# The differential stage's input split without its norm, and the norm's factor applied later

### What does this kernel compute?

```python
def rmsnorm(x, g):
    return x * rsqrt(mean(x * x, axis=-1) + 1e-6) * g

x = x + mla_mixer(rmsnorm(x, attn_norm_g[0]), ...)
x = x + conv_ffn(rmsnorm(x, ffn_norm_g[0]), ...)          # first feed-forward layer
h = rmsnorm(x, attn_norm_g[1])
q, k, v = split(h @ w_qkv)                                # 8 heads, each 2 x 64 wide for q and k, 128 for v
q, k = [concat([apply_rope(z[..., :16], cos, sin), z[..., 16:]]) for z in (q, k)]
a = softmax(q1 @ k1.T / 8) - lam * softmax(q2 @ k2.T / 8)
x = x + (rmsnorm(a @ v) * (1 - lam_init)) @ w_o
x = x + conv_ffn(rmsnorm(x, ffn_norm_g[1]), ...)
return rmsnorm(x, final_norm_g)
```

### What does the change do?

The attention stage's input is split as `gain * x`, without the factor. For tiles 0 to 5 this is done while the feed-forward layer's last group of products still runs; the last tile's addition and the rest of the split move into the attention stage. The squares of whole tiles are summed meanwhile (three additions on GpSimd, four on VectorE), TensorE sums them over the partitions in the middle of Q0 and spreads the factor in the middle of K1. The factor then multiplies the sine and cosine tables once, in place, which scales every K and Q, and it is the per-partition scale of the turned values in `take_turned_v` and `low_v`: there one instruction over four tiles becomes four instructions over one tile each. The first head's five projections go to four different PSUM places instead of one. In both feed-forward layers the buffers of the split input are laid out in another order, and one load of the layer's end waits for a later product.

```diff
+def unscaled_high(act, u, k):
+    act.activation(u.hh[:, k, :], u.x[:, k, :], ACT.Copy, scale=u.gain(k)).then_inc(u.hi_ready, 1)
+
+def unscaled_low(dve, u, k):
+    dve.wait_ge(u.hi_ready, k + 1)
+    dve.scalar_tensor_tensor(u.hl[:, k, :], u.x[:, k, :], u.gain(k), u.hh[:, k, :].bitcast(F32),
+                             ALU.mult, ALU.subtract).then_inc(u.lo_done, 1)
+
+def unscaled_square(act, u, k):
+    need(act, u.nm.sq_added, k - len(u.places))
+    act.activation(u.place(k), u.x[:, k, :], ACT.Square).then_inc(u.nm.sq_ready, 1)
+
+def unscaled_add(eng, u, n):
+    eng.wait_ge(u.nm.sq_ready, n + 1)
+    if n == 1:
+        ins = eng.tensor_tensor(u.total, u.place(0), u.place(1), ALU.add)
+    else:
+        eng.wait_ge(u.nm.sq_added, n - 1)
+        ins = eng.tensor_tensor(u.total, u.total, u.place(n), ALU.add)
+    ins.then_inc(u.nm.sq_added, 1)
...
@@ feed-forward layer, load of the second group of the down-projection
-            sp.wait_ge(prod, product_no(PAIRS - 1, "P6"))
+            sp.wait_ge(prod, product_no(PAIRS - 1, "P5"))
             load_y(1, 1)
-            sp.wait_ge(prod, product_no(PAIRS - 1, "P5"))
...
@@ feed-forward layer, ScalarE
+            if unscaled:
+                for k in range(KT - 1):
+                    act.wait_ge(acc_added, ADDS * (GROUPS - 1) + 2 * k + 2)
+                    unscaled_high(act, unscaled, k)
+                    if k == 0:
+                        ahead.split_high(act, last_use)
+                    if 0 < k < KT - 2:
+                        unscaled_square(act, unscaled, k - 1)
+                return
...
@@ feed-forward layer, GpSimd, VectorE, TensorE
+                ahead.split_low(pool)
+                for n in range(1, unscaled.EARLY_ADDS):
+                    unscaled_add(pool, unscaled, n)
+                return
...
+                    if end and m > 0:
+                        unscaled_low(dve, unscaled, m - 1)
...
+            if unscaled:
+                return
             norm_sum_halves(pe, out_norm, ones, 2 * KT - 2, 2 * KT - 1)
...
@@ attention stage, ScalarE
-                act.activation(v_hi[:, tiles, :], proj_ps[:].rearrange("p (k m) -> p k m", m=P),
-                               ACT.Copy).then_inc(v_hi_done, 1)
+                for t in range(tiles.start, tiles.stop):
+                    mm = act.activation(v_hi[:, t, :], proj_ps[:, t % 4 * P:(t % 4 + 1) * P], ACT.Copy,
+                                        scale=nm.stat[:, t:t + 1])
+                mm.then_inc(v_hi_done, 1)
...
-            for k, half in nm.steps:
-                norm_high(act, nm, k, half)
...
+            for half in range(2):
+                cols = slice(half * HALF, (half + 1) * HALF)
+                act.wait_ge(unscaled.last_added, half + 1)
+                act.activation(hh[:, KT - 1, cols], x[:, KT - 1, cols], ACT.Copy,
+                               scale=unscaled.gain(KT - 1)).then_inc(unscaled.last_hi, 1)
+            for k in range(KT - 3, KT):
+                unscaled_square(act, unscaled, k)
+            split_high(act, first_v, 0)
+            take(0, K0)
+            take(0, Q0, DIFF_SCALE)
+            norm_root(act, nm)
+            for half in range(2):
+                cols = slice(half * HALF, (half + 1) * HALF)
+                act.wait_ge(nm.spread, half + 1)
+                act.activation(factor[:, cols], s_ps[1][:, cols], ACT.Copy).then_inc(factor_done, 1)
+            take(0, K1)
             high_parts(0, 0, K0)
-            take(0, K1)
...
@@ attention stage, GpSimd
-            norm_pool(pool, nm, lambda: split_low(pool, first_v, 0))
-            pool.wait_ge(tables_loaded, 32)
+            split_low(pool, first_v, 0)
+            pool.wait_ge(cosine_scaled, 1)
             by_cosine(0, K0)
             by_cosine(0, Q0)
+            pool.wait_ge(cosine_scaled, 2)
             by_cosine(0, K1)
...
@@ attention stage, VectorE
-                dve.tensor_tensor(v_lo[:, tiles, :], proj_ps[:].rearrange("p (k m) -> p k m", m=P),
-                                  v_hi[:, tiles, :].bitcast(F32), ALU.subtract).then_inc(proj_taken, 1)
+                for t in range(tiles.start, tiles.stop):
+                    mm = dve.scalar_tensor_tensor(v_lo[:, t, :], proj_ps[:, t % 4 * P:(t % 4 + 1) * P], nm.stat[:, t:t + 1],
+                                                  v_hi[:, t, :].bitcast(F32), ALU.mult, ALU.subtract)
+                mm.then_inc(proj_taken, 1)
...
-            norm_dve(dve, nm)
+            for half in range(2):
+                cols = slice(half * HALF, (half + 1) * HALF)
+                dve.tensor_tensor(x[:, KT - 1, cols], x[:, KT - 1, cols], pending[half], ALU.add) \
+                   .then_inc(unscaled.last_added, 1)
+            for half in range(2):
+                cols = slice(half * HALF, (half + 1) * HALF)
+                for k in (KT - 2, KT - 1):
+                    if k == KT - 1:
+                        dve.wait_ge(unscaled.last_hi, half + 1)
+                    dve.scalar_tensor_tensor(hl[:, k, cols], x[:, k, cols], unscaled.gain(k), hh[:, k, cols].bitcast(F32),
+                                             ALU.mult, ALU.subtract).then_inc(unscaled.late_lo, 1)
+            for n in range(unscaled.EARLY_ADDS, KT):
+                unscaled_add(dve, unscaled, n)
+            norm_mean(dve, nm)
+            norm_rstd(dve, nm)
+
+            def scale_tables(half):
+                cols = slice(half * HALF, (half + 1) * HALF)
+                for table, scaled in ((cosine, cosine_scaled), (sine, sine_scaled)):
+                    dve.tensor_tensor(table[:, cols], table[:, cols], factor[:, cols], ALU.mult).then_inc(scaled, 1)
...
+            shuffle(0, K0)
+            shuffle(0, Q0)
             dve.wait_ge(tables_loaded, 32)
+            dve.wait_ge(factor_done, 1)
+            scale_tables(0)
+            dve.wait_ge(sine_scaled, 1)
             for use in (K0, Q0):
-                shuffle(0, use)
                 rotate(0, use)
+            dve.wait_ge(factor_done, 2)
+            scale_tables(1)
             low_key(0, 0, K0)
             shuffle(0, K1)
+            dve.wait_ge(sine_scaled, 2)
             rotate(0, K1)
             low_key(0, 0, K1)
...
@@ attention stage, TensorE
-            norm_spread(pe, nm, cst[:, C_IDENT:C_IDENT + P])
             project(0, K0, wkv, 0)
-            project(0, Q0, wq, 0)
-            project(0, K1, wkv, 0)
+            project(0, Q0, wq, 0, lambda: norm_sum(pe, nm, ones, KT - 1))
+            project(0, K1, wkv, 0, lambda: norm_spread(pe, nm, cst[:, C_IDENT:C_IDENT + P]))
             project(0, V0, first_v, 0)
             project(0, V1, first_v, 0)
```

More of the change, by code:

```diff
@@ L288, in norm_spread, with __init__, squares_in, place @@
                 mm.then_inc(nm.spread, 1)
+class Unscaled:
+    EARLY_LOWS, EARLY_ADDS = KT - 2, 4
+    def __init__(self, nm, sem, x, hh, hl, gain):
+        self.nm, self.x, self.hh, self.hl, self.gain = nm, x, hh, hl, gain
+        self.hi_ready = sem("unscaled_hi")
+        self.lo_done = sem("unscaled_lo")
+        self.last_added, self.last_hi, self.late_lo = sem("last_added"), sem("last_hi"), sem("late_lo")
+    def squares_in(self, space, more):
+        self.total = space[:, 0, :]
+        self.places = [space[:, 1, :], space[:, 2, :], more[:, 0, :], more[:, 1, :], more[:, 2, :]]
+    def place(self, k):
+        return self.places[k % len(self.places)]
+def unscaled_high(act, u, k):
[15 more added lines that the diff above has]
+    ins.then_inc(u.nm.sq_added, 1)
 def norm_wait(pe, nm, k, half):
@@ L642 @@
 PAIRS = FT
+HIGH_AT = {B11: 0, B21: 1, B22: 2, T3: 6, T2: 8, T1: 9, T4: 12}
+LOW_AT = {B22: 3, B11: 4, B21: 5, T3: 7, T2: 10, T1: 11, T4: 13}
 def product_no(p, name):
@@ L752, in split_low, with ffn_phase @@
         split_low(pool, self.blocks.plain[0], 0)
-def ffn_phase(nc, layer, x, x_out, x_dram, y_dram, up_dram, down_dram, vecs, cst, ones, nm, out_norm, blocks, spaces, ahead):
+def ffn_phase(nc, layer, x, x_out, x_dram, y_dram, up_dram, down_dram, vecs, cst, ones, nm, out_norm, unscaled, blocks, spaces,
+              ahead):
     tag = f"ffn{layer}_"
@@ L763, in sem @@
             return nc.alloc_semaphore(name=tag + name)
-        b_hi = at("b_hi", [P, 7, 4, HALF], F32R, HX_HI_AT)
-        b_lo = at("b_lo", [P, 7, 4, HALF], F32R, HX_LO_AT)
+        blocks_of_x = at("b", [P, 14, 4, HALF], F32R, HX_AT)
+        b_hi = {t: blocks_of_x[:, place] for t, place in HIGH_AT.items()}
+        b_lo = {t: blocks_of_x[:, place] for t, place in LOW_AT.items()}
         parts = at("parts", [P, 3, HALF], F32, PARTS_AT)
@@ L787, in ffn_phase @@
         down_a = at("down_raw", [P, 2, KT, P], F32, X_IN_AT + 24 * KB)
-        down_a_hi, down_a_lo = at("down_hi", [P, 2, KT, P], F32R, HX_HI_AT), at("down_lo", [P, 2, KT, P], F32R, HX_HI_AT + 8 * KB)
+        down_a_hi, down_a_lo = [at("down" + part, [P, 2, KT, P], F32R, HX_AT + 8 * KB * place[B22])
+                                for part, place in (("_hi", HIGH_AT), ("_lo", LOW_AT))]
```

(87 more changed lines are left out.)

### What does the profiler show before the change?

How to read it: one execution, slowest core, us unless ns; L and a number is a source line. 1 busy time by engine, 2 the same in 40 slices (tenths; PEclk the granted TensorE clock), 3 DMA queues, 4 the chain that set the end, 5 groups by cost and what they waited for, 6 DMA issues and landing times. The chain is left out here.

```text
span 2849.6 us, 40261 instructions
## 1 busy us (share of the span) xinstructions
PE 2733.4 (96%) x13708; PEld 2300.8 (81%) x13708; DVE 1775.3 (62%) x2481; ACT 1355.8 (48%) x2102; POOL 1454.9 (51%) x1119
## 2 busy tenths in 40 slices
PE   8899999999989999999989999998898999999998
PEld 6788888877778888788878888887786888887886
DVE  6577777773655454555578888888527544555555
ACT  5577777763444444411246665666424444442112
POOL 2355555542587777544543333332236877774443
PEclk9999999999999999999999999999999999999998
DMA  3000000003122222523020000000421221225221
GB/s 138 23 11 10 7 7 7 17 1 137 70 89 73 81 88 88 199 89 112 21 113 23 31 30 31 30 23 26 160 96 45 89 82 73 88 88 207 89 88 59
DMA packets 54395, 195.37 MB, mean 69 GB/s; under 512 B 6544, under 2 KB 9872, under 8 KB 53776
## 3 DMA queue, kind: packets, MB, share of 16 engines
q1 hardware_dynamic: 54288, 193.95, 18.7%
HBM read 148.84 MB, written 45.09 MB: 68 GB/s over the span
## 5 line engine op out<-in xcount | busy, mean ns | idle before, releaser
L1209 PE MATMUL ffn_ps<-ffn_b_hi,weights_hi 128*128 128x512 f32 x704 | 278.7, 396 | 18.9 <-POOL weights_lo L720 10.1
L1210 PE MATMUL ffn_ps<-ffn_b_lo,weights_hi 128*128 128x512 f32 x704 | 276.8, 393 | 0.0
L1211 PE MATMUL ffn_ps<-ffn_b_hi,weights_lo 128*128 128x512 f32 x704 | 276.7, 393 | 0.0
L360 POOL TENSOR_TENSOR weights_lo<-weights_raw,weights_hi 128x1024 fp32r<-128x1024 f32 (+2 forms) x65 | 127.3, 1963 | 215.9 <-ACT weights_hi L355 215.8
L1100 POOL TENSOR_TENSOR ffn_y_lo<-ffn_y_raw,ffn_y_hi 128x1024 fp32r<-128x1024 f32 x44 | 108.9, 2497 | 231.1 <-ACT ffn_y_hi L1030 231.1
L720 POOL TENSOR_TENSOR up_local_lo<-up_sums,up_local_hi 128x512 fp32r<-128x512 f32 x126 | 171.2, 1361 | 97.0 <-ACT up_local_hi L715 97.0
L2301 ACT ACTIVATE dif_p<-dif_s,dif_neg_max 128x1024 f32<-128x1024 f32 x128 | 142.1, 1113 | 121.4 <-DVE dif_neg_max L2488 111.1
L1209 PE MATMUL ffn_ps<-ffn_b_hi,up_local_hi 128*128 128x512 f32 x504 | 196.3, 389 | 0.0
L1210 PE MATMUL ffn_ps<-ffn_b_lo,up_local_hi 128*128 128x512 f32 x504 | 196.1, 389 | 0.0
L1211 PE MATMUL ffn_ps<-ffn_b_hi,up_local_lo 128*128 128x512 f32 x504 | 196.0, 389 | 0.0
L1030 ACT ACTIVATE ffn_y_hi<-ffn_y_raw 128x1024 fp32r<-128x1024 f32 x44 | 44.2, 1051 | 315.0 <-PE ffn_ps L1211 315.0
(11 more groups left out here) (353 smaller groups left out, 8506.5 us busy)
## 6 DMA issues: line engine op xcount, KB each, us to landing
weights_raw<-in_up SPq DMA_DIRECT2D x44, 512.0 KB, 3.7
up_raw<-in_up SPq DMA_DIRECT2D x44, 512.0 KB, 4.2
ffn_products<-ffn_conv SPq DMA_DIRECT2D x44, 512.0 KB, 2.7
ffn_y_raw<-ffn_products SPq DMA_DIRECT2D x44, 512.0 KB, 4.0
ffn_down_raw<-in_down SPq DMA_DIRECT2D x24, 512.0 KB, 6.1
weights_raw<-in_diff_qkv SPq DMA_DIRECT2D x23, 512.0 KB, 3.5
weights_raw<-in_down SPq DMA_DIRECT2D x20, 512.0 KB, 6.0
x_spill<-x_in SPq DMA_DIRECT2D x16, 512.0 KB, 3.8
```

What stands on the lines that cost most here:

```text
L360: pool.tensor_tensor(w.lo[:], w.raw[:], w.hi[:].bitcast(F32), ALU.subtract).then_inc(w.lo_done, 1)
L1209: pe.matmul(out, hi, x_hi, start=start, stop=False, skip_group_check=True)
L1210: pe.matmul(out, hi, x_lo, start=False, stop=False, skip_group_check=True)
L1211: return pe.matmul(out, lo, x_hi, start=False, stop=stop, skip_group_check=True)
```

### What were the times without the change?

| what | value |
|---|---|
| time, median of 3 runs | 2861.57 us (2858.95 to 2864.34) |
| the profiled execution, its own time | 2851.65 us |
| its span | 2849.6 us |
| TensorE products (PE) busy | 2733.4 us, 96% |
| VectorE (DVE) busy | 1775.3 us, 62% |
| GpSimd (POOL) busy | 1454.9 us, 51% |
| ScalarE (ACT) busy | 1355.8 us, 48% |
| mean granted TensorE clock | 0.984 |

### What was predicted before the run?

TensorE was taken to bound the kernel nearly everywhere (2733 of 2850 us busy). A hand-over gain of 10.5 us less about 5 us lost over the heads made it 5.5 to 6 us faster: 2855.5 us, range 2848.5 to 2862.

### Did it help?

Run time stayed within half a per cent, up by 0.17%.

The changed kernel takes 2867.44 us (median of 12 runs, 2860.76 to 2869.94), the kernel before 2862.63 us beside it (12 runs, 2858.79 to 2865.08): ratio 1.0017, 95% interval 1.001 to 1.0025. It is 4.8 us slower. The two profiled executions lie further apart, at 2866.66 and 2851.65 us, because the first profile of the kernel before caught an unusually short execution; a second one took 2862.43 us.

The account below looks back on a forecast made before the run.

Parts of the forecast that it names:

- After the change K0 can start about 1 us after the last product. I estimate K0, Q0 and half of K1 at 14 us: Hand-over from feed-forward layer to attention: early K0 start and 14 us of products bring the factor near 1443 us.
- the 10.5 us: Forecast gain at the hand-over from feed-forward layer to attention: first scores start near 1461 us, about 10.5 us earlier.
- That chain stays: Hand-over, from VectorE turning K0 to scores: 17.2 us remain; four table products add about 2.8, early shuffles remove 1.8.
- The first turn costs 0.5 us a head: Every head, first set of turned values: four pieces of 128 columns cost TensorE 0.5 us more per head.
- The second about 0.2, since the next projection starts just behind it: Every head, second set of turned values: the four small pieces cost about 0.2 us more per head.
- The other side that I named: Heads: small pieces cost nearly twice as much, 16 us in all, giving about 2867 us; chance of slower 0.14.

### Why was the prediction wrong?

**The main cause of the measured outcome.** The change is 4.8 us slower because every head now takes its transposed values in four instructions of 128 columns per set instead of one of 512. TensorE needs the one PSUM bank between the two sets and waits 1.58 us for it instead of 0.60: 0.98 us more in each of the heads 1 to 6, 5.9 us in all, about as much in slot 3 of the first head (8.35 us in the changed kernel, 7.49 with one instruction per set put back), and 0.69 us in slot 4 of the last. With these instructions alone put into the kernel before, it took 2867.94 us against 2861.01; with them alone taken out of the changed kernel, 2858.51 against 2867.43. The other half of the change, the shorter hand-over between feed-forward layer and attention, gave back too little: 2.6 and 4.0 us in two pairs of traces, less 2.15 us in the first slot behind it.

The account, from one pair of traces of one chip (a slot is measured from its first score product to the next slot's): hand-over 47.3 to 43.3 us, first slot 7.25 to 9.40, slot 3 of six heads +5.9, slots 3 and 4 of the first head +1.7, the first slot of head 1 -0.4, slot 4 of the last head +0.7. That sums to +6.0 us; the medians of that session differ by 6.4. Slots that differ as much between executions of one kernel are left out (slot 0 of head 4, 8.27 and 9.91 us in the kernel before; slot 5 of the last head, 8.16 and 12.55), so the near agreement proves less than the two runs that add and remove the small instructions. The new order of the split input's buffers and the load that waits longer were not tried alone. The last product of the first feed-forward layer ended at 1424 to 1430 us in the traces without the change and at 1428 to 1430 in those with it, which shows no cost of theirs there. Behind the heads, from the last slot's first scores to the end, the traces took 838 to 840 us without the change and 839 to 843 with it, so a cost of a few us there is not excluded.

**"After the change K0 can start about 1 us after the last product. I estimate K0, Q0 and half of K1 at 14 us": the step that failed.** With 1.5 us of waiting for the square sum and 3 us for sum and spread that adds up to 19.5 us, and I forecast the factor near 1443 us, 19 us after the end of the last feed-forward product (the 47.5 us of the hand-over before count from that end too, 1424.07, not from the product's start). In two traces of the changed kernel it came after 26.4 and 24.8 us. K0 started after 4.7 us, and the products of K0, Q0 and half of K1 took 17.1 and 16.4 us. The sum was waited for 0.93 and 0.03 us, less than forecast, but only because K0 was late. Two things were missing.

- VectorE was taken to leave the feed-forward layer with TensorE. A low part of 1024 columns takes 1.27 us alone. Beside GpSimd's additions three of them took 2.2 to 2.4 us each, VectorE ended 3.6 us after the last product, and K0 started 4.7 us after it. With GpSimd's additions cut to one column, the same passes took 1.27 us and K0 started after 1.41 us. The Trainium skill, page "SBUF — State Buffer", section "Who interferes with whom", says that a VectorE instruction with two SBUF inputs contends with a GpSimd instruction that reads SBUF, and it calls the shared port pair an exclusive lock. The trace agrees: a pass that began at 1426.78 us, beside an addition that ended at 1428.12, ended at 1429.20, 1.08 us behind it, and VectorE's additions from PSUM, with one SBUF input, kept 0.68 us each beside the same addition. The square sum paid for the same thing a second time: one of VectorE's four additions of squares took 3.23 us instead of 1.22, beside GpSimd's low part of a weight tile, and ended 1.08 us behind that. This one was seen in the traces of the changed kernel and of the run with GpSimd's additions cut, and not tried alone.
- TensorE's clock was taken as full once the long norm was gone. It was not, after the waits that remained. In the first trace K0 ran at a granted clock of 0.57 in its first microseconds and the end of Q0 at 0.51; in the second K0 ran at 0.50 for 5.5 us. The two losses stand in for each other: when K0 started 3.3 us earlier, TensorE waited 2.55 us for the square sum, the next 7 us ran at 0.56, and the kernel was no faster (2867.64 us). Only with all seven additions of squares cut to one column, so that neither of the two waits was left (4.7 us at K0 and the one for the sum), did the clock stay at 1.00 there: K0, Q0 and half of K1 took 13.7 us, the factor came after 18.8 us, the scores 37.2 us after the last product, and the kernel took 2860.25 us. So the 10.5 us were what this order of work allows when the square sum costs nothing: the 14 us were right for a full clock, and what was put too low was VectorE's work beside GpSimd and what the clock costs behind the waits for it.

**"That chain stays", 18.2 us from the factor at the tables to the first scores:** right. It took 18.45 us in the changed kernel (1454.45 to 1472.90).

**The first slot was left out of the sum.** The projections now end 4.66 us before the first scores, which wait for the keys. The first scores behind that wait ran at a clock of 0.50, where those of the kernel before ran at 1.00 after 0.61 us of waiting, and the first slot took 2.15 us longer in both pairs of traces.

**"The first turn costs 0.5 us a head" (the first of the two transposed sets): mis-sized by half.** The place was right, and that TensorE waits there already. But I gave 0.25 us more to each set of four on each engine, from no row, and it was 0.54 on ScalarE and 0.44 on VectorE, one behind the other: 0.98 us. On ScalarE the pieces start (1.14 - 0.37) / 3 = 0.26 us apart, with 0.37 us for one piece, on VectorE (1.13 - 0.34) / 3 = 0.26 us, and the last has to end too. An estimate was at hand: the Trainium skill, page "VectorE: DVE Perf Modes", section "The TRN2 errata — SBUF-src ops pay a fixed extra latency per instruction", gives 172 + N cycles at 1.2 GHz for ScalarE and 120 + N at 0.96 GHz for VectorE from PSUM, 0.25 and 0.26 us for 128 columns. The trace agrees with that as the distance of two starts, 0.26 us on both; one piece itself lasted 0.37 and 0.34 us.

**"The second about 0.2, since the next projection starts just behind it":** wrong in the safe direction. TensorE does wait 0.38 us there now, but the distance from slot 4 to slot 5 of heads 1 to 6 changed by less than 0.05 us: the probability transposes just before no longer wait (0.24 us before) and start 0.40 us earlier in the slot, so in head 3 the projection starts 3.52 us into the slot, where it started after 3.53.

**The other side that I named** was the small pieces at twice their price, 2 us a head, with 2867 us. The time is that by luck: the pieces cost about 1 us a head, and the hand-over gave a quarter to two fifths of its 10.5 us.

### What carries over to other kernels?

Cutting one eviction of 512 columns into four of 128 with a scale cost 0.54 us on ScalarE and 0.44 us on VectorE here, and where a bank waits for both, one behind the other, the sum is paid every time round; look for a place where the scale can ride on an instruction that is not in the loop's tightest turn-around. Work moved under a busy stage must be costed beside its neighbours there, and what is taken off the front of a stage can come back as a wait and a slower clock behind it: trace what TensorE does next before booking the gain.

### What did the runs show that was not expected?

- The hand-over took 43.2 us when TensorE began 3.3 us earlier (with GpSimd's additions cut to one column), and 43.3 us in the second trace of the changed kernel: 24.89 and 24.98 us from the last product to the end of the spread. A wait of 2.55 us in front of sixteen products of one column was followed by 7 us at a granted clock of 0.56.
- Executions of one kernel, 2851.65 and 2862.43 us, differ in many places (mean granted clock 0.984 and 0.981), while slot 3 keeps 7.17 us in both. In slot 0 of head 4, 9.91 us instead of 8.27, 3.4 us ran at a clock of 0.50. Lengths of a repeated slot told the cause from two traces; whole spans would have told 15 us instead of 4.8.
